# PEER experts on eight cores: v rows loaded once a core, in the last tile that names them

## The chip, the cores and the metric

One Trainium2 chip, all eight cores. Each core runs the same program on its own 32 of the 256 tokens, and no core waits for another. The time is that of the slowest core in device microseconds (us). PE is the matmul engine (TensorE), PEld its weight loads, DVE the vector engine, ACT ScalarE, POOL GpSimd, SP the queue that issues the plain loads.

## What is computed

One layer: a gMLP group and a latent attention, mixed by `w_out`, and then the part that the change touches, retrieval of single-neuron experts, on the normed x:

```python
def retrieve(xblk):
    t = xblk.shape[0]
    q = (xblk @ w_q).reshape(t, PEER_HEADS, 2, PEER_D_HALF)
    s = jnp.einsum('thpd,hpnd->thpn', q, subkeys).astype(jnp.float32)
    sv, si = lax.top_k(s, PEER_TOPK)
    cand = (sv[:, :, 0, :, None] + sv[:, :, 1, None, :]).reshape(t, PEER_HEADS, PEER_TOPK * PEER_TOPK)
    cand_id = (si[:, :, 0, :, None] * PEER_N_KEYS + si[:, :, 1, None, :]).reshape(t, PEER_HEADS, PEER_TOPK * PEER_TOPK)
    top_s, top_pos = lax.top_k(cand, PEER_TOPK)
    experts = jnp.take_along_axis(cand_id, top_pos, axis=-1)
    g = jax.nn.softmax(top_s, axis=-1).astype(xblk.dtype)
    u = u_tab[experts]
    a = jax.nn.gelu(jnp.einsum('thkd,td->thk', u, xblk))
    vv = v_tab[experts]
    return jnp.einsum('thk,thkd->td', g * a, vv)
```

Here 8 heads each pick 16 of 16384 experts for a token; a row of `u_tab` or `v_tab` is 2048 float32, 8 KB. A core's 32 tokens make 32 x 8 x 16 = 4096 picks.

## The kernel before

All weights come through a ring of 14 slots of 128 x 2048 float32 (1.049 MB). SP loads the weights in the order of their use. The last are the query weights `w_pq`, 16 query tiles (`query_tile`, two to a load), 8 for each **half** of the heads. After a half's 8 tiles PE turns the queries (`turn_retrieval`) and takes the key scores; DVE finds the 16 best of 128 twice, the 16 best of 256 sums and the expert numbers (`top_keys`, `top_pairs`, `expert_of_pairs`); one matmul lays the picks out (`spread_picks`) and DVE writes them as `idx`, another lays out the softmax gates (`spread_gates`). Half 0's picks are made while half 1's query tiles still run.

The 4096 picks of a core are 32 **tiles** of 128 rows, 16 to a half; a tile holds the picks of two tokens and four heads. POOL issues one indirect DMA, a **gather**, for each tile of u and of v, in the order of the list `GATHERS` (u 0, u 1, v 0, u 2, v 1, ...), 64 in all. Each waits for its half's `idx` and for the ring slot of the gather 14 places ahead of it (`freed`): a u slot is free when DVE has taken that tile's dots, a v slot when PE has used it. POOL works in order, so whatever waits holds back all gathers after it.

For a tile n PE writes the two tokens' x rows over 128 partitions into four PSUM banks (`spread_tokens`, L960), DVE multiplies the u rows with them and sums (L677, one instruction of 2048 columns, `dots`), ACT takes the gelu (L449), DVE makes a 32-wide coefficient row for each partition (`coefficients`, L670), and PE adds coefficient times v row into a bank (L978). PE can write the next tile's tokens only after the dot has read the banks. The last v tile comes in three pieces (`PIECES`, L353), each multiplied (L984), added (L688) and stored by itself.

The lines that count:

```python
GATHERS = [("u", 0)] + [g for n in range(TILES) for g in ([("u", n + 1)] if n + 1 < TILES else []) + [("v", n)]]
...
                pool.wait_ge(S["idx_ready"], half + 1)

                pool.wait_ge(*freed(G0 + g - SLOTS))
```

## Time and profile before

| what | before |
|---|---|
| median of 3 runs | 409.97 us (409.94 to 410.89) |
| the profiled execution's own time | 409.25 us |
| its span, first to last instruction, slowest core (6) | 407.5 us (the eight cores 403.6 to 407.5) |
| moved by DMA on core 6 | 133.81 MB, mean 328 GB/s |
| of that the gathers | 67.11 MB |
| busy: PE, DVE, POOL, ACT | 65%, 38%, 17%, 9% of the span |

Busy shares are averages over stages with different limits. A stage is read from the slices of the span, from windows of it, and from what each engine waited for there. PE's share counts matmuls in a pipeline, not work at its peak. PEclk is the clock granted to PE as a part of 2.4 GHz. All times in the rows are from the start of core 6's span.

### The profile page before, as it was taken

To read this page: it belongs to the slowest core of one execution; us is meant where nothing else is said; L and a number is where in the kernel's file an instruction comes from. 1 tells how busy PE (TensorE), PEld (TensorE's weight loads), DVE (VectorE), ACT (ScalarE), POOL (GpSimd) and SP (SyncE) were. 2 spreads that over 40 slices of the span, in tenths; PEclk is the share of its full clock that TensorE was granted. 3 is DMA by queue.
4 is the path that set the end of the run, shared out by engine and by line. 5 is a ranking of instruction groups with operands and counts; after the bars stand their busy time and mean duration, and the time that the engine had idled before them with its cause. 6 is when DMAs were issued, how large, how long until landed. Compare 5 with 4: busy or idle time off the path is not lost. (4 is left out here: it accounts for less than half of the span.)

```text
span 407.5 us, 3606 instructions; the slowest of 8 cores (403.6 to 407.5 us)
## 1 busy us (share of the span) xinstructions
PE 264.1 (65%) x1447; PEld 88.8 (22%) x1447; DVE 153.2 (38%) x255; ACT 38.5 (9%) x90; POOL 71.1 (17%) x87
## 2 busy tenths in 40 slices
PE   3989699999975545564650485546555565574554
PEld 1445364463321102122220111101101011011011
DVE  2280344400041002547208557743433434435334
ACT  2320332220030000002011000000000000000000
POOL 1000200000030000000570045532323223240000
PEclk9999699989998665868655569985565555655555
DMA  7999999999999999999999999999999999999992
GB/s 202 324 319 352 340 347 347 343 348 330 339 343 328 325 348 347 343 343 345 330 299 346 343 347 337 340 342 345 323 319 351 335 343 343 340 343 337 329 335 97
DMA packets 16600, 133.81 MB, mean 328 GB/s; under 512 B 1988, under 2 KB 2628, under 8 KB 5064
## 3 DMA queue, kind: packets, MB, share of 16 engines
q0 software_dynamic: 9376, 67.11, 48.6%
q1 hardware_dynamic: 7208, 66.48, 48.1%
q8 instruction: 11, 0.18, 0.2%
q14 instruction: 5, 0.04, 0.1%
HBM read 133.32 MB, written 0.26 MB: 328 GB/s over the span
## 5 line engine op out<-in xcount | busy, mean ns | idle before, releaser
L677 DVE CUSTOM_DVE_ANT_0 sq<-ring,psum 128x2048 f32<-128x2048 f32 x32 | 73.2, 2288 | 82.7 <-DMA ring<-in_peer_u,idx 72.2
L960 PE MATMUL psum<-xt,ht 96*128 96x512 bf16 x128 | 51.6, 547 | 72.0 <-DVE dot L677 71.6
L978 PE MATMUL psum<-ring,coef 128*32 128x512 f32 x248 | 53.3, 947 | 3.7 <-DMA ring<-in_peer_v,idx 3.6
L357 POOL DMA_INDIRECT ring<-in_peer_u,idx x32 | 30.2, 943 | 111.4 <-DVE idx L653 77.0
L357 POOL DMA_INDIRECT ring<-in_peer_v,idx x31 | 29.0, 936 | 72.9 <-PE psum L978 51.8
L960 PEld LDWEIGHTS psum<-xt,ht 96*128 96x128 bf16 x128 | 12.5, 119 | 131.8 <-DVE dot L677 117.2
L701 PE MATMUL psum<-ring,xt 128*32 128x256 f32 x256 | 25.0, 554 | 20.2 <-DMA ring<-in_w_pq 20.0
L838 PE MATMUL psum<-ring,ht 128*128 128x512 f32 x64 | 32.8, 637 | 0.0
L701 PE MATMUL psum<-ring,mixt 128*32 128x512 f32 x128 | 22.1, 833 | 14.7 <-DMA ring<-in_w_out 14.7
L449 ACT ACTIVATE dot_act<-dot 128x1 f32<-128x1 f32 x32 | 6.5, 203 | 174.5 <-DVE dot L677 174.5
L723 PE MATMUL psum<-ring,ht 128*128 128x320 f32 x64 | 22.7, 479 | 0.0
L701 PE MATMUL psum<-ring,ht 128*32 128x128 f32 (+1 forms) x256 | 17.4, 345 | 3.3 <-DMA ring<-in_w_lat 3.2
L701 PEld LDWEIGHTS psum<-ring,xt 128*32 128x32 f32 x256 | 10.2, 148 | 32.8 <-DMA ring<-in_w_pq 21.2
L465 DVE CUSTOM_DVE_ANT_0 sq<-sq 128x1024 f32<-128x1024 f32 x1 | 3.5, 3491 | 34.8 <-ACT sq L423 34.8
L838 PEld LDWEIGHTS psum<-ring,ht 128*128 128x128 f32 x64 | 11.4, 198 | 13.6 <-issue 13.6
L670 DVE TENSOR_SCALAR coef<-patterns,dot_act,gates 128x32 f32<-128x32 f32 x32 | 9.6, 300 | 10.9 <-DVE dot L677 10.2
L577 DVE TENSOR_TENSOR x<-psum,x_quad 128x512 f32<-128x512 f32 x1 | 0.7, 691 | 32.5 <-PE psum L701 32.5
L723 PEld LDWEIGHTS psum<-ring,ht 128*128 128x128 f32 x64 | 11.3, 197 | 6.2 <-issue 3.9
L978 PEld LDWEIGHTS psum<-ring,coef 128*32 128x32 f32 x248 | 6.0, 133 | 26.6 <-issue 21.2
L701 PEld LDWEIGHTS psum<-ring,mixt 128*32 128x32 f32 x128 | 4.5, 134 | 28.7 <-DMA ring<-in_w_out 15.4
L701 PEld LDWEIGHTS psum<-ring,ht 128*32 128x32 f32 x256 | 5.1, 110 | 24.5 <-issue 17.2
L337 POOL TENSOR_TENSOR ws<-ws,consts 128x256 f32<-128x256 f32 x1 | 0.7, 722 | 55.7 <-DMA ws<-in_ws 55.7
(196 smaller groups left out, 194.5 us busy)
## 6 DMA issues: line engine op xcount, KB each, us to landing
...
ring<-in_w_ukv SPq DMA_DIRECT2D x2, 1024.0 KB, 26.6
...
```

Source lines behind the costliest of these rows:

```text
L337: G.tensor_tensor(ws[:, :, :], ws[:, :, :], repeat(const("causal"), HEADS), ALU.mult).then_inc(S["ws_masked"], 1)
L357: G.indirect_dma_start(ring[:, (G0 + g) % SLOTS, :], None, d["peer_" + what], bass.IndirectOffsetOnAxis(idx[:, half, pair:pair + 1], 0)).t ...
L449: A(dot_act[:, n:n + 1], dot[:, n:n + 1], ACT.Gelu_apprx_tanh).then_inc(S["acts"], 1)
L465: return V.tensor_tensor_reduce(junk_, x, x, 1.0, 0.0, ALU.mult, ALU.add, st[:, cols])
L577: V.tensor_tensor(x2[:, :], bank[2], x_quad[:, :], ALU.add).then_inc(S["x2_done"], 1)
L670: V.tensor_scalar(coef[:, n % 2, :], patterns[:, a:a + T], dot_act[:, n:n + 1], gates[:, half, pair:pair + 1], ALU.mult, ALU.mult).then_in ...
L677: V.tensor_tensor_reduce(junk, ring[:, use % SLOTS, :], psum[:, 4:8, :].rearrange("p b n -> p (b n)"), 1.0, 0.0, ALU.mult, ALU.add, dot[:, ...
L701: ins = MM(psum[T * j:T * (j + 1), b, 0:width], stationary, moving[:, j * width:(j + 1) * width], start=first, stop=last)
L723: ins = MM(bank[1 + b][:, 0:KVC], ht[:, k, b * P:(b + 1) * P], w[:, a * LAT + Q_RANK:(a + 1) * LAT], start=k == 0, stop=k == KD - 1)
L838: MM(bank[4 + m], ht[:, k, 0:P], w[:, GW + m * QC:GW + (m + 1) * QC], start=k == 0, stop=k == KD - 1)
L960: ins = MM(bank[4 + j], pick_row[0:PARTS * T, n % PAIRS].rearrange("p a n -> p (a n)"), x_rows[0:PARTS * T, QC * j:QC * (j + 1)], start=Tr ...
L978: ins = MM(psum[T * j:T * (j + 1), 2, :], coef[:, n % 2, :], w[:, :, j, :], start=n == 0, stop=n == TILES - 2)
```

## The change

On the chip each core builds a 128 x 128 table, one field for each expert number, which holds a code of the last tile (and partition) that picks this expert. The number is split in i = number / 128 and j = number mod 128. `one_hots` (DVE) makes for each tile a one-hot row of i and one of j, the second scaled by the tile's code, as bf16; `tabulate` (PE) multiplies them into the table, one bank for each half, and turns the one-hots of i; ACT copies these out; `copy_predicated` merges the two halves. For a group of four tiles `look_up` (PE) then reads the rows i of the table and `look` (DVE) picks field j out of them, and `place_block` (DVE) compares the code found with the tile's own, for blocks of 4, 12 and 16 tiles. Where a later tile is named, `idx_v` gets a number beyond the bound, and the v gather, which now has a bounds check, leaves this row out. The coefficient of such a pick must go to the row in the later tile: ACT makes `shares`, DVE marks the place (`mark_places`), PE carries it over (`spread_coefficients`) and DVE adds it to `coefs` (`collect`). Two rows of the same expert in one tile are both loaded.

The order of the gathers is now u 0 to u 11, then v 0, u 12, v 1, u 13, ... and v 20 to v 31 at the end. A v gather waits for `idx_v_ready` in place of `idx_ready`. A dot is taken in two halves of 1024 columns, and PE may write half of the next tile's tokens after the first. The tiles that only the early stages use now share one piece of SBUF (`early`) with the new ones, which changes no instruction there.

Taking out v rows is done by what the data hold. For the given inputs the reference's picks, laid out in these tiles, name 460 of core 6's 4096 v rows again in a later tile (460 to 516 over the cores), by v tile from 0 on: 26, 27, 27, 23, 15, 24, 24, 33, 28, 12, 19, 17, 12, 15, 20, 7, 18, 14, 21, 15, 10, 8, 7, 8, 8, 5, 6, 6, 2, 3, 0, 0.

```diff
+LAG = 12
+GROUP = 4
+BLOCKS = [(0, 4), (4, 16), (16, TILES)]
+CODE0, CODE_STEP, CODE_HALF = 64 << 7, 12 << 7, 1 << 15
+ABSENT = NKEYS * NKEYS
...
-GATHERS = [("u", 0)] + [g for n in range(TILES) for g in ([("u", n + 1)] if n + 1 < TILES else []) + [("v", n)]]
+GATHERS = [("u", n) for n in range(LAG)] + [g for n in range(TILES) for g in [("v", n)] + ([("u", n + LAG)] if n + LAG < TILES else [])]
...
+                if what == "u":
+                    pool.wait_ge(S["idx_ready"], half + 1)
+                else:
+                    pool.wait_ge(S["idx_v_ready"], 1 + [a <= tile < b for a, b in BLOCKS].index(True))
...
+                elif what == "v":
+                    G.indirect_dma_start(ring[:, (G0 + g) % SLOTS, :], None, d["peer_v"], bass.IndirectOffsetOnAxis(idx_v[:, tile:tile + 1], 0),
+                                         bounds_check=ABSENT - 1, oob_is_err=False).then_inc(rows_in[g % SLOTS], 16)
...
+                for g in range(half * GROUP, (half + 1) * GROUP):
+                    act.wait_ge(S["turned_mm"], g + 1)
+                    A(turned_i[:, GROUP * g:GROUP * (g + 1), :].rearrange("p g n -> p (g n)"), bank[(7, 2)[g % 2]], ACT.Copy).then_inc(S["turned_out"], 1)
+                act.wait_ge(S["table_mm"], half + 1)
+                A((table, table1)[half], bank[5 + half][:, 0:NKEYS], ACT.Copy).then_inc(S["table_out"], 1)
...
-                A(dot_act[:, n:n + 1], dot[:, n:n + 1], ACT.Gelu_apprx_tanh).then_inc(S["acts"], 1)
+                A(dot_act[:, n:n + 1], dot[:, 1, n:n + 1], ACT.Gelu_apprx_tanh, bias=dot[:, 0, n:n + 1]).then_inc(S["acts"], 1)
+                act.wait_ge(S["acts"], n + 1)
+                A(coef[:, n % 2, :], token_gates[:, n, :], ACT.Copy, scale=dot_act[:, n:n + 1]).then_inc(S["coef_set"], 1)
+                act.wait_ge(S["coef_set"], n + 1)
+                act.wait_ge(S["tiles_hot"], 1 + [a <= n < b for a, b in BLOCKS].index(True))
+                if n >= 2:
+                    act.wait_ge(S["shares_mm"], n - 1)
+                for a in range(2):
+                    ins = A(shares[:, n % 2, n:TILES, a], hot_tile[:, n, n:TILES], ACT.Copy, scale=coef[:, n % 2, a:a + 1])
+                ins.then_inc(S["shares_ready"], 1)
...
+            def one_hots(half):
+                V.tensor_scalar(eij[:, 0, :], idx[:, half, :], 7, None, ALU.logical_shift_right)
+                step(V.tensor_scalar(eij[:, 1, :], idx[:, half, :], NKEYS - 1, None, ALU.bitwise_and))
+                step(V.tensor_copy(eijf[:, half, :, :], eij[:, :, :]))
+                if half:
+                    dve.wait_ge(S["table_mm"], half)
+                    dve.wait_ge(S["turned_mm"], half * GROUP)
+                own = own_bits[:, 0, :].bitcast(F32)
+                for m in range(PAIRS):
+                    n = half * PAIRS + m
+                    V.tensor_scalar(hot_i[:, m, :], key_count[:, :], eijf[:, half, 0, m:m + 1], None, ALU.is_equal)
+                    ins = V.tensor_scalar(hot_j[:, m, :], key_count[:, :], eijf[:, half, 1, m:m + 1], own[:, n:n + 1], ALU.is_equal, ALU.mult)
+                    if m % GROUP == GROUP - 1:
+                        ins.then_inc(S["hot_ready"], 1)
...
+            def look(g):
+                dve.wait_ge(S["look_mm"], g + 1)
+                for a in range(GROUP):
+                    n = g * GROUP + a
+                    ins = V.scalar_tensor_tensor(looks[:, a, :], key_count[:, :], eijf[:, n // PAIRS, 1, n % PAIRS:n % PAIRS + 1],
+                                                 bank[0][:, a * P:(a + 1) * P], ALU.is_equal, ALU.mult, accum_out=code[:, n:n + 1])
+                ins.then_inc(S["looked"], 1)
+                dve.wait_ge(S["looked"], g + 1)
...
+            def place_block(b):
+                ns = slice(*BLOCKS[b])
+                width = ns.stop - ns.start
+                step(V.tensor_scalar(found[:, 0, ns], code[:, ns].bitcast(U32), 16, None, ALU.logical_shift_right))
+                step(V.tensor_scalar(found[:, 1, ns], found[:, 0, ns], 3 << 7, None, ALU.bitwise_and))
+                step(V.copy_predicated(found[:, 0, ns], found[:, 1, ns], own_bits[:, 1, ns]))
+                step(V.tensor_tensor(place[:, 0, ns], found[:, 0, ns], own_code[:, ns], ALU.not_equal))
+                idx_flat = idx[:, :, :].rearrange("p a n -> p (a n)")
+                ins = V.scalar_tensor_tensor(idx_v[:, ns], place[:, 0, ns], float(ABSENT), idx_flat[:, ns], ALU.mult, ALU.add)
+                if b == len(BLOCKS) - 1:
+                    step(ins)
+                    for i, (a, n) in enumerate(PIECES):
+                        ins = V.tensor_scalar(idx_last[:, i:i + 1], idx_v[:, TILES - 1:TILES], float(4 // n), float(a // n), ALU.mult, ALU.add)
+                ins.then_inc(S["idx_v_ready"], 1)
+                V.tensor_scalar(found[:, 1, ns], found[:, 0, ns], P - 1, None, ALU.bitwise_and)
+                step(V.tensor_scalar(found[:, 0, ns], found[:, 0, ns], 7, None, ALU.logical_shift_right))
+                step(V.tensor_copy(place[:, :, ns], found[:, :, ns]))
+                V.tensor_tensor(hot_tile[:, ns, :], over(place[:, 0, ns], TILES), repeat(tile_code[:, :], width), ALU.is_equal).then_inc(S["tiles_hot"], 1)
...
+            def mark_places(n):
+                V.tensor_scalar(hot_place[:, n % 2, :], key_count[:, :], place[:, 1, n:n + 1], None, ALU.is_equal).then_inc(S["places_hot"], 1)
+            def collect(n):
+                pair = n % PAIRS
+                dve.wait_ge(S["shares_mm"], n + 1)
+                at = coefs[:, n:TILES, 2 * pair:2 * pair + 2]
+                V.tensor_tensor(at, bank[SHARE_BANKS[n % 2]][:, 0:2 * (TILES - n)].rearrange("p (r a) -> p r a", a=2), at, ALU.add).then_inc(S["coef_ready"], 1)
...
+            dve.wait_ge(S["table_out"], HALVES)
+            V.copy_predicated(table, table1.bitcast(mybir.dt.uint16), table1).then_inc(S["table_ready"], 1)
+            look(0)
+            place_block(0)
+            dve.wait_ge(S["coefs_set"], 1)
...
-                dve.wait_ge(S["xb_ready"], n + 1)
-                V.tensor_tensor_reduce(junk, ring[:, use % SLOTS, :], psum[:, 4:8, :].rearrange("p b n -> p (b n)"),
-                                       1.0, 0.0, ALU.mult, ALU.add, dot[:, n:n + 1]).then_inc(S["dots"], 1)
+                for a in range(2):
+                    dve.wait_ge(S["xb_ready"], 2 * n + a + 1)
+                    cs = slice(a * D // 2, (a + 1) * D // 2)
+                    V.tensor_tensor_reduce(junk[:, cs], ring[:, use % SLOTS, cs], psum[:, 4 + 2 * a:6 + 2 * a, :].rearrange("p b n -> p (b n)"),
+                                           1.0, 0.0, ALU.mult, ALU.add, dot[:, a, n:n + 1]).then_inc(S[("first_dots", "dots")[a]], 1)
+                dve.wait_ge(S["first_dots"], n + 1)
                 dve.wait_ge(S["dots"], n + 1)
-                coefficients(n)
+                if n >= 2:
+                    collect(n - 2)
+                mark_places(n)
+                if n < 2 * GROUP - 1:
+                    look(n + 1)
+                if n == GROUP - 2:
+                    place_block(1)
+                if n == 2 * GROUP - 2:
+                    place_block(2)
+            collect(TILES - 2)
+            collect(TILES - 1)
...
+            def tabulate(half):
+                for g in range(half * GROUP, (half + 1) * GROUP):
+                    pe.wait_ge(S["hot_ready"], g + 1)
+                    if g == 0:
+                        pe.wait_ge(S["x_rows_set"], 1)
+                    if g >= 2:
+                        pe.wait_ge(S["turned_out"], g - 1)
+                    for a in range(GROUP):
+                        m = (g * GROUP + a) % PAIRS
+                        ins = MM(bank[5 + half][:, 0:NKEYS], hot_i[:, m, :], hot_j[:, m, :], start=m == 0, stop=m == PAIRS - 1)
+                    if g % GROUP == GROUP - 1:
+                        ins.then_inc(S["table_mm"], 1)
+                    for a in range(GROUP):
+                        m = (g * GROUP + a) % PAIRS
+                        ins = MM(bank[(7, 2)[g % 2]][:, a * P:(a + 1) * P], hot_i[:, m, :], ident16[:, :], start=True, stop=True)
+                    ins.then_inc(S["turned_mm"], 1)
+            def look_up(g):
+                if g == 0:
+                    pe.wait_ge(S["table_ready"], 1)
+                    pe.wait_ge(S["turned_out"], HALVES * GROUP)
+                else:
+                    pe.wait_ge(S["looked"], g)
+                for a in range(GROUP):
+                    ins = MM(bank[0][:, a * P:(a + 1) * P], turned_i[:, g * GROUP + a, :], table, start=True, stop=True)
+                ins.then_inc(S["look_mm"], 1)
...
-                if n == N_Q // 2 + 3:
+                if n == N_Q // 2 + 6:
+                    tabulate(0)
                     spread_gates(0)
             turn_retrieval(1)
             key_scores(1)
             spread_picks(1)
+            tabulate(1)
             spread_gates(1)
...
+            def spread_coefficients(n):
+                pe.wait_ge(S["shares_ready"], n + 1)
+                pe.wait_ge(S["places_hot"], n + 1)
+                MM(bank[SHARE_BANKS[n % 2]][:, 0:2 * (TILES - n)], hot_place[:, n % 2, :], shares[:, n % 2, n:TILES, :].rearrange("p r a -> p (r a)"),
+                   start=True, stop=True).then_inc(S["shares_mm"], 1)
...
+            look_up(0)
+            for n in range(TILES):
+                spread_tokens(n)
+                if n < 2 * GROUP - 1:
+                    look_up(n + 1)
+                if n >= 2:
+                    spread_coefficients(n - 2)
+                if n >= LAG:
+                    add_rows(n - LAG)
+            for n in range(TILES - LAG, TILES):
+                add_rows(n)
+                if n < TILES - LAG + 2:
+                    spread_coefficients(n + LAG - 2)
```

GpSimd's queue from the first gather on, before:

```order
L357 DMA ring<-in_peer_u,idx 128x2048 [waits w_used,idx_ready] x2
L357 DMA ring<-in_peer_v,idx 128x2048 [waits w_used,idx_ready]
L357 DMA ring<-in_peer_u,idx 128x2048 [waits w_used,idx_ready]
...
L357 DMA ring<-in_peer_v,idx 128x2048 [waits dots,idx_ready]
L357 DMA ring<-in_peer_u,idx 128x2048 [waits dots,idx_ready]
L357 DMA ring<-in_peer_v,idx 128x2048 [waits v_used,idx_ready]
```

and now (after the rows shown, v and u alternate with waits on `dots` for twelve gathers):

```order
L383 DMA ring<-in_peer_u,idx 128x2048 [waits w_used,idx_ready] x12
L380 DMA ring<-in_peer_v,idx_v 128x2048 [waits w_used,idx_v_ready]
L383 DMA ring<-in_peer_u,idx 128x2048 [waits w_used,idx_ready]
L380 DMA ring<-in_peer_v,idx_v 128x2048 [waits dots,idx_v_ready]
L383 DMA ring<-in_peer_u,idx 128x2048 [waits dots,idx_ready]
...
L380 DMA ring<-in_peer_v,idx_v 128x2048 [waits v_used,idx_v_ready]
```

Of the 14 gathers that wait for no dot, 14 needed only half 0's picks before; now 12 do.

PE between the last two query tiles and the first token spread; `early` is the one-hots and the table. Before:

```order
L701 MATMUL psum<-ring,xt 32x256 [waits slot_in4]
L701 MATMUL psum<-ring,xt 32x256 x7
L701 MATMUL psum<-ring,xt 32x256 [waits slot_in4]
L701 MATMUL psum<-ring,xt 32x256 x7
L898 MATMUL psum<-patterns,xt 128x128 [waits qs_out]
...
L917 MATMUL psum<-patterns,picks 128x16 [waits idx_ready,picks_ready]
L926 MATMUL psum<-patterns,picks 128x16 [waits gates_set,x_rows_set,gates_ready]
L960 MATMUL psum<-xt,ht 128x512 [waits gates_set,x_rows_set,pick_row_set]
```

and now (the group L1061, L1066 stands four times at each place):

```order
L815 MATMUL psum<-ring,xt 32x256 [waits slot_in4]
L815 MATMUL psum<-ring,xt 32x256 x7
L1061 MATMUL psum<-early 128x128 [waits x_rows_set,hot_ready]
L1061 MATMUL psum<-early 128x128 x3
L1066 MATMUL psum<-ident,early 128x128 x4
...
L1040 MATMUL psum<-patterns,picks 128x16 [waits x_rows_set,gates_ready]
L815 MATMUL psum<-ring,xt 32x256 [waits slot_in4]
...
L1031 MATMUL psum<-patterns,picks 128x16 [waits idx_ready,picks_ready]
L1061 MATMUL psum<-early 128x128 [waits turned_out,hot_ready]
...
L1077 MATMUL psum<-early 128x128 [waits table_ready,gates_set,turned_out,x_rows_set,pick_row_set]
```

Half 0's table stands between query tiles 14 and 15, half 1's between the picks and the first look-up, which is ahead of the first token spread.

DVE from the first dot on, before:

```order
L677 ISA sq,dot<-ring,psum 128x2048 [waits xb_ready,rows_in0,gates_set]
L677 ISA dot 128x1
L670 TENSOR_SCALAR coef<-patterns,dot_act,gates 128x32 [waits acts,dots]
L677 ISA sq,dot<-ring,psum 128x2048 [waits xb_ready,rows_in1]
```

and now, for tile 3:

```order
L779 ISA sq,dot<-ring,psum 128x1024 [waits xb_ready,rows_in3]
L779 ISA dot 128x1
L779 ISA sq,dot<-ring,psum 128x1024 [waits xb_ready]
L779 ISA dot 128x1
L765 TENSOR_TENSOR ht<-psum,ht 128x31x2 [waits shares_mm,dots,first_dots]
L758 TENSOR_SCALAR early<-key_count,early 128x128
L704 SCALAR_TENSOR_TENSOR sq,early<-key_count,early,psum 128x128 [waits look_mm]
L704 SCALAR_TENSOR_TENSOR sq,early<-key_count,early,psum 128x128 x3
L779 ISA sq,dot<-ring,psum 128x1024 [waits xb_ready,rows_in4,looked]
```

The look instructions (L704) stand behind the dots of tiles 0 to 6; a block of place instructions comes after those of tiles 2 and 6.

## Rows read from the trace of the kernel before

**Rows 1.** The page: DMA share and GB/s in 40 slices, and the gather queue.
```profile
DMA  7999999999999999999999999999999999999992
GB/s 202 324 319 352 340 347 347 343 348 330 339 343 328 325 348 347 343 343 345 330 299 346 343 347 337 340 342 345 323 319 351 335 343 343 340 343 337 329 335 97
...
q0 software_dynamic: 9376, 67.11, 48.6%
```
**Rows 2.** The page: the chain that ended last, by engine and by line.
```profile
DMA 10%; PE 2%; issue 0%; DVE 0%; POOLq 0%
DMA ring<-in_peer_v,idx 10%; PE psum L978 1%; PE psum L960 0%; PE psum L984 0%; DVE xn L688 0%; POOLq L350 0%
```
**Rows 3.** The page's costliest group: busy, mean ns, idle before it, releaser.
```profile
L677 DVE CUSTOM_DVE_ANT_0 sq<-ring,psum 128x2048 f32<-128x2048 f32 x32 | 73.2, 2288 | 82.7 <-DMA ring<-in_peer_u,idx 72.2
```
**Rows 4.** Windows: us, busy of each engine, granted clock, DMA share, GB/s.
```profile
core 6: us, PE busy (x) PEld busy (x) DVE busy (x) ACT busy (x) POOL busy (x), PEclk, DMA share, GB/s
...
206.00:238.00 32.00, 14.14 (x74) 4.79 (x74) 17.17 (x51) 3.24 (x8) 7.53 (x9) 0.50 1.00 337
238.00:403.00 165.00, 95.30 (x360) 17.31 (x364) 75.62 (x90) 6.08 (x30) 46.84 (x50) 0.63 0.97 330
```
**Rows 5.** Timeline of GpSimd: gathers 1, 14 and 15 of 64.
```profile
196.20 1.15 POOL L357 DMA_INDIRECT ring<-in_peer_u,idx  x1 [77.03 <-DVE idx L653]
...
212.56 0.94 POOL L357 DMA_INDIRECT ring<-in_peer_u,idx  x1 [0.31 <-issue]
230.03 0.94 POOL L357 DMA_INDIRECT ring<-in_peer_v,idx  x1 [16.54 <-DVE dot L677]
```
**Rows 6.** Timeline of all engines: start, us, what, idle before and releaser.
```profile
206.03 3.64 PE L701 MATMUL psum<-ring,xt 128*32 128x256 f32 x32 [4.47 <-DMA ring<-in_w_pq]
...
213.06 0.49 DVE L604 MAX8 sv<-sq 128x8 f32<-128x128 f32 x2 [14.74 <-ACT sq L442]
...
223.07 0.17 DVE L653 CAST idx<-psum 128x16 uint32<-128x16 f32 x1
...
224.92 1.87 PE L960 MATMUL psum<-xt,ht 96*128 96x512 bf16 x4 [0.36 <-DVE gates L659]
...
226.96 2.29 DVE L677 CUSTOM_DVE_ANT_0 sq<-ring,psum 128x2048 f32<-128x2048 f32 x1 [2.19 <-PE psum L960]
229.18 0.08 DVE L677 DVE_READ_ACCUMULATOR2_ANT dot<- 128x1 f32 x1
...
231.35 2.29 DVE L677 CUSTOM_DVE_ANT_0 sq<-ring,psum 128x2048 f32<-128x2048 f32 x1 [1.45 <-PE psum L960]
...
235.53 1.94 PE L978 MATMUL psum<-ring,coef 128*32 128x512 f32 x8
```
**Rows 7.** Groups by line and shape: xcount, busy us, mean ns, idle before.
```profile
L670 DVE TENSOR_SCALAR coef<-patterns,dot_act,gates 128x32 f32<-128x32 f32 x32 | 9.6, 300 | 10.9 <-DVE dot L677 10.2 <-ACT dot_act L449 0.7
...
L571 DVE SCALAR_TENSOR_TENSOR oa<-oa,gains,u 128x128 f32<-128x128 f32 x2 | 0.6, 349 | 0.0
...
L626 DVE TENSOR_SCALAR gate<-top 128x16 f32<-128x16 f32 x2 | 0.5, 236 | 0.1
...
L504 DVE TENSOR_SCALAR cq<-cq,rr 128x128 f32<-128x128 f32 x1 | 0.3, 287 | 0.0
...
L432 ACT ACTIVATE sq<-x 128x512 f32<-128x512 f32 x1 | 0.6, 631 | 30.3 <-DVE x L577 30.3
...
L881 PE MATMUL psum<-patterns,x 128*128 128x128 f32 x4 | 1.1, 434 | 0.8 <-DVE x L577 0.8
```
**Rows 8.** Timeline of the vector engine: small instructions one after another.
```profile
218.90 0.17 DVE L631 TENSOR_SCALAR ij<-pos 128x16 uint32<-128x16 uint32 x1
218.98 0.17 DVE L632 TENSOR_SCALAR ij<-pos 128x16 uint32<-128x16 uint32 x1
219.06 0.17 DVE L633 CAST sif<-si 128x32 f32<-128x32 uint32 x1
219.27 0.18 DVE L634 CAST ijf<-ij 128x32 f32<-128x32 uint32 x1
```

108 lines of the change are left out of this document (58 added, 50 removed).

## The prediction

> **What bounds the kernel now.** I began with the slices of the span. From the second slice to the last but one the 16 DMA engines are busy at nine tenths or more and move 299 to 352 GB/s, while no compute engine comes near that share over the second half [rows 1]. The chain that ended last says the same: its longest piece by far is the wait for the last v rows to land [rows 2]. The costliest groups then show that the vector engine, which takes the dots, spends 72.2 of its 82.7 us of idle time on u rows still in flight [rows 3]. So bytes set the end: the gather queue carries 67.11 MB, 64 gathers of 128 x 8192 B = 1.049 MB, and from 238 to 403 us the core receives 330 GB/s, one gather in 3.18 us [rows 1, 4]. After the last landing only the last tile's products, one addition and the stores are left, and the change keeps these.
>
> The second thing to see is what covers the handover from weights to gathers. The last query weights are in at 206.03. The next picks (half 1) are ready at 223.07 + 0.17 = 223.2, and the first dot starts at 226.96 [rows 6]. Over these 20 us DMA never pauses [rows 4], because 14 gathers, one for each ring slot, were issued between 196.20 and 212.56. The fifteenth goes out at 230.03, as soon as dot 0 has freed a slot [rows 5]. How much was left by then? 165 us at 330 GB/s are 54.5 MB, so about 12.6 MB, 12 gathers, are in by 238 to 239; I take **238.5**. Fourteen would last to 245. The reserve was 15 us.
>
> **What it removes.** A v row named again in a later tile is skipped. I counted the picks that the reference makes for the given inputs: on core 6, the core shown, 460 of the 4096 v rows are named again (460 to 516 over the eight cores), 166 of them in v tiles 0 to 6, none in the last tile. 460 x 8192 B = 3.77 MB, at 330 GB/s **11.4 us**. That is the whole gain. It holds if a skipped row costs the DMA engines nothing. No row here shows a masked gather: I take zero, and the other end is the full price of a row, no gain. The masked issue itself on gpsimd took 0.94 us unmasked [rows 5], against 3.18 us of transfer, so even twice that is hidden.
>
> **What it adds at the handover.** Now only 12 gathers (u 0 to 11) may go before the first v gather, and that one needs the table of both halves. Everything behind it on gpsimd's queue, u 12 first, waits too. I follow the chain to the first v gather.
> - Half 0's table: 32 bf16 matmuls of 128 columns and their weight loads, between query tiles 14 and 15, where PE already is on the path from the weights (206.03) to the picks (223.2). Four fp32 turns of the same size took 1.1 us, 0.27 each; the four 512-column bf16 matmuls took 1.87, so a quarter of one is 0.12 [rows 6, 7]. Between them I take 0.2: 6.4 us (3.7 to 8.8). The gate spread (0.6) comes there too. Picks at **230.2**. The granted clock is 0.50 in this stretch [rows 4], the lower level, 1.2 GHz.
> - One-hots of half 1: 32 vector instructions of 128 bf16 columns. Small ones start 0.08 us apart [rows 8]; a 128-column one with one pointer lasts 0.29 and one more pointer adds some 0.06 (0.30 for the 32-column one with two) [rows 7]. Bounds 2.7 and 10.2 us, I take 7.0, and 0.5 for the three before: 237.7. The half-0 ones stand in the vector engine's idle stretch before 213.06 [rows 6] and cost nothing; without that cover they would cost the same 7.
> - PE's last group 1.6, ScalarE's copies of 512 (0.63 [rows 7]) and 128 columns with their handoffs 1.1: 240.4. The merge 0.3, four look-up matmuls 0.9, four reading instructions 1.4, five dependent small ones at 0.21 (219.06 to 219.27 [rows 8]) 1.1: first v gather at **244.1**.
> - Four more small instructions, 0.9: first dot at **245.0** instead of 226.96.
>
> So DMA runs dry at 238.5 and gather 12 comes 5.6 us late. That alone would be half of the gain.
>
> **What it adds to the dots.** Gathers 14 to 25 each need a slot freed by dots 0 to 11, and no v slot frees before PE adds v tile 0, which stands behind dot 11 in its order. Before, each dot set free two slots (its own and a v tile's) every 4.4 us (226.96 to 231.35, [rows 6]). Now each frees one. The period of a dot: two halves of 1024 columns, 2.29 + 0.08 + one more start and read, 2.47. The two waits 0.1, collecting 0.25, marking 0.22 (128 columns), and for the first seven tiles four look instructions. A 128 x 128 one of that kind lasted 0.35 [rows 7] and starts overlap a little; with the handoff 1.4. Together **4.45** with look (3.6 to 5.2), **3.05** without (2.8 to 3.5). The bigger blocks of place instructions after tiles 2 and 6 add 2.2 + 2.8. PE needs 1.9 for the tokens, 0.8 for the look-up and 0.6 for the coefficients in that time and stays behind cover, ScalarE with four instructions near 0.2 as well. Halving the dot gives back the 1.45 us that each dot waited for PE before (the start at 231.35, [rows 6]), which is in the 4.45 already. So
> dot 0 ends at 247.5; dot 11 at 247.5 + 7 x 4.45 + 4 x 3.05 + 5.0 = **295.9**.
> Then the rest of the token spread 0.9, coefficients 0.6, v tile 0 on PE 1.94, the issue 0.94 and about 1 to the first bytes: gather 26 flows at **301.3**. From there on each period frees two slots and DMA is full again.
>
> **The sum.** Between 238.5 and 301.3, 62.8 us, gathers 12 to 25 move 14 x 1.049 MB less 166 rows, 13.32 MB, 40.4 us of work. Idle: 22.4 us. Saved: 11.4. Net +11.0 on the profiled execution's own 409.25 (span 407.5): **420.3**. That execution lies 0.7 under the median of the runs, 409.97, which is within what a measurement can tell (about 0.3%, 1.2 us). With every term at its low end dot 11 ends at 278.4 and the time is 402.8; with every one at its high end 312.4 and 436.8. The two sides cancel if dot 11 ends at 284.9.
>
> The Trainium skill (VectorE: DVE Perf Modes, section on the TRN2 errata, and its tier table) gives a vector instruction 58 cycles plus its columns over the mode's factor, 120 from PSUM, and four columns a cycle for bf16 scalar operations. An estimate by that page: one-hots 3.0 us, the 28 looks behind dots 0.37 us a tile cheaper, in all 6.6 us less, 413.7. The trace agrees with it only on the small ones' distance (80 ns); the 128-column one's 287 ns is over twice what it gives. Everything else here stands without it.
>
> **Rivals.**
> 1. *The handover is shorter and the skipped bytes win (406.0; faster).* The place is the vector engine from the half-1 picks to dot 11: 60 small instructions there. If they keep nearly the 0.08 us distance [rows 8], the first dot starts at 236 and a period is 3.8 with look and 3.0 without: dot 11 ends at 236 + 2.5 + 26.6 + 12.0 + 4.5 = 281.6, the idle time is 8.1 and the net -3.3, 406.0. It decides where dot 11 ends before 284.9. For it: small vector instructions overlap at 0.08. Against: pointers and PSUM sources lasted 0.24 to 0.35 [rows 7]. With no gap at all, 397.9 is the floor.
> 2. *A skipped row takes its DMA time anyway.* Then nothing is saved and the idle time is 62.8 - 44.5 = 18.3: 427.6. Nothing in the trace speaks to it; the queue's megabytes would.
> 3. *The gap is longer*: PE at 1.2 GHz with weight loads in series, one-hots at full duration, periods above 5: around 432.
>
> **How the numbers follow.** Forecast, a starved handover of 14 to 31 us of idle (412 to 429): 0.62. Rival 1 (398 to 408): 0.17. Rival 2: 0.06. Rival 3 (429 to 437): 0.10. The last 0.05 is for a balance within 0.3%. Faster by over 0.3%: 0.17; within 0.3%: 0.05; slower by over 0.3%: 0.62 + 0.06 + 0.10 = 0.78. Range 404 to 431: it cuts the fast end of rival 1 and most of rival 3.
>
> **What would show it.** Right: DMA share well under one in a stretch from about 238 to 300, the wait of gpsimd's v and u issues on dots there; first v issue near 244; dots 4 to 5 us apart for seven tiles; gather queue 63.3 MB. Tail as before. Wrong: the slices full at the handover (rival 1), or 67.1 MB in the queue (rival 2), or a first dot before 238. If the periods are right but DMA later runs faster than 330 GB/s, the sum is too high by 1 us for each 1% of that.

## The result and the profile after

| | before | after |
|---|---|---|
| median of the runs, us | 409.96 (409.62 to 410.89) | 417.86 (416.89 to 419.82) |
| ratio of the undisturbed runs | 1 | 1.0168, 95% interval 1.0143 to 1.0192 |
| profiled execution, us (span) | 409.25 (407.5, core 6) | 416.89 (415.1, core 1) |
| spans of cores 0 to 3, us | 403.6 to 405.2 | 410.8 to 415.1 |
| spans of cores 4 to 7, us | 404.4 to 407.5 | 406.5 to 409.0 |

The change makes the kernel slower by 1.7%. In some executions one die runs slower whatever the kernel; the ratios leave these out, the medians keep them. The slowest core is another one now, and the two dies, alike before, lie 5.7 us apart. That second difference is in no step of the prediction. The page of after, core 1: DMA and GB/s in 40 slices of 10.4 us, then the packets and the gather queue.

```profile
DMA  7999999999999999999999919757999999999994
GB/s 206 312 321 344 337 343 341 336 343 332 344 346 335 328 345 347 336 338 347 317 331 340 325 29 309 277 196 238 324 334 349 339 341 340 334 341 326 328 342 185
DMA packets 16606, 129.98 MB, mean 313 GB/s; under 512 B 2464, under 2 KB 3104, under 8 KB 5540
...
q0 software_dynamic: 9376, 63.22, 45.2%
```

Against [rows 1], four of the five slices from 238.7 to 290.6 us have lost DMA time, the first nearly all of it (29 GB/s; the second, at 309, hardly any); outside them the line is as full as before. The gather queue carries 63.22 MB in place of 67.11: rows named again are not moved. Its packets are still 9376, but 476 more in the whole kernel are under 512 B (2464, before 1988): what a skipped row leaves behind is a tiny packet.

The same page, chain and costliest groups: the tail is the v rows as before [rows 2]; the dots wait 28.2 us for u rows where they waited 72.2 [rows 3]; the issue of the v gathers, now 995 ns each, waits 29.5 us for `idx_v`.

```profile
DMA ring<-in_peer_v,idx_v 9%; PE psum L1127 1%; DVE sq L779 0%; PE psum L1106 0%; DVE x L798 0%; DVE xn L802 0%; PE psum L1116 0%; DVEq L116 0%; POOLq L380 0%; DVE dot L779 0%; POOLq L372 0%
...
L779 DVE CUSTOM_DVE_ANT_0 sq<-ring,psum 128x1024 f32<-128x1024 f32 x64 | 75.7, 1216 | 32.0 <-DMA ring<-in_peer_u,idx 28.2
...
L383 POOL DMA_INDIRECT ring<-in_peer_u,idx x32 | 30.2, 944 | 106.4 <-DVE idx L742 73.8
L380 POOL DMA_INDIRECT ring<-in_peer_v,idx_v x31 | 30.9, 995 | 82.0 <-DVE idx_v L718 29.5
```

The timeline of GpSimd on core 1 is the starved handover gather by gather: the twelfth, the first v gather, and then each one behind a dot.

```profile
209.65 0.94 POOL L383 DMA_INDIRECT ring<-in_peer_u,idx  x1 [0.27 <-issue]
214.38 0.94 POOL L383 DMA_INDIRECT ring<-in_peer_u,idx  x1 [3.79 <-remote]
244.86 1.00 POOL L380 DMA_INDIRECT ring<-in_peer_v,idx_v  x1 [29.54 <-DVE idx_v L718]
246.13 0.94 POOL L383 DMA_INDIRECT ring<-in_peer_u,idx  x1 [0.27 <-issue]
247.87 1.00 POOL L380 DMA_INDIRECT ring<-in_peer_v,idx_v  x1 [0.80 <-DVE dot L779]
251.66 0.93 POOL L383 DMA_INDIRECT ring<-in_peer_u,idx  x1 [2.79 <-DVE dot L779]
255.61 1.00 POOL L380 DMA_INDIRECT ring<-in_peer_v,idx_v  x1 [3.02 <-DVE dot L779]
261.42 0.94 POOL L383 DMA_INDIRECT ring<-in_peer_u,idx  x1 [4.81 <-DVE dot L779]
```

The 3.02 and 4.81 are where a block of places stands between two dots. On core 6, the core that the prediction modelled, the first v gather goes out 7.4 us earlier:

```profile
210.34 0.94 POOL L383 DMA_INDIRECT ring<-in_peer_u,idx  x1 [0.31 <-issue]
237.49 1.00 POOL L380 DMA_INDIRECT ring<-in_peer_v,idx_v  x1 [26.21 <-DVE idx_v L718]
```

Windows of after, core 1 and then core 6 (us, busy of each engine, granted clock, DMA share, GB/s):

```profile
238.00:292.00 54.00, 37.37 (x124) 14.66 (x125) 50.10 (x178) 16.02 (x52) 13.55 (x14) 0.50 0.66 212
...
238.00:284.00 46.00, 32.26 (x94) 11.78 (x94) 44.19 (x148) 14.68 (x49) 12.62 (x14) 0.50 0.77 248
```

The vector engine is busy 50.10 of 54 us: it is what the gathers wait for. At 330 GB/s core 1 lost 54 x (1 - 212/330) = 19.3 us and core 6 46 x (1 - 248/330) = 11.4. By the tiny packets 476 rows were skipped on core 1, 11.8 us, and 456 on core 6, 11.3 us. So core 6 should come out even: it came 1.5 us after its 407.5 in the profile of before, and 3.6 after 405.4, its median in the next seven runs of that kernel. Core 1 should be 7.5 us late: it came 11.5 after its 403.6 in the profile of before, and 9.7 after 405.4, its median in the same seven. The account leaves 2 to 4 us open on each.

The step that had no term is on core 1 between 208 and 214 us. Timeline of after, core 1, TensorE in half 0's table (32 matmuls that follow one another on core 6 from 207.43 to 210.84):

```profile
208.05 0.50 PE L1061 MATMUL psum<-early 128*128 128x128 bf16 x3
...
209.19 0.28 PE L1061 MATMUL psum<-early 128*128 128x128 bf16 x1 [0.64 <-issue]
...
211.36 0.26 PE L1066 MATMUL psum<-ident,early 128*128 128x128 bf16 x1 [1.89 <-issue]
...
212.10 0.29 PE L1066 MATMUL psum<-ident,early 128*128 128x128 bf16 x1 [0.48 <-issue]
...
213.62 0.63 PE L1061 MATMUL psum<-early 128*128 128x128 bf16 x4
...
213.89 0.60 ACT L473 ACTIVATE early<-psum 128x512 bf16<-128x512 f32 x1 [21.06 <-PE psum L1066]
```

The profile shows nothing that these matmuls wait for but the engine's own issue; ScalarE and GpSimd (its 214.38 above, "remote") are held in the same stretch. All of cores 0 to 3 show it, none of cores 4 to 7. It is in the kernel before, too. GpSimd of core 1, kernel before:

```profile
206.63 0.94 POOL L357 DMA_INDIRECT ring<-in_peer_u,idx  x1 [0.27 <-issue]
211.56 0.93 POOL L357 DMA_INDIRECT ring<-in_peer_v,idx  x1 [4.00 <-remote]
```

There the reserve of 14 gathers hid it; core 6, from which the rows ahead of the prediction were read, has no such row. I call it **the stop**.

On core 6 the unbroken table did something else that the prediction had no term for. Windows of before and then after, core 6:

```profile
211.00:216.00 5.00, 1.08 (x16) 0.60 (x16) 2.80 (x17) 0.76 (x2) 1.89 (x3) 0.50 0.98 316
...
207.00:210.00 3.00, 3.00 (x32) 2.40 (x24) 0.00 (x0) 1.20 (x2) 2.39 (x3) 0.50 0.99 320
211.00:216.00 5.00, 2.10 (x35) 0.94 (x34) 1.68 (x11) 1.88 (x5) 0.28 (x1) 1.00 0.99 331
```

TensorE was busy without a break from 205.57 on, and behind that its granted clock stands at 1.00 (2.4 GHz) where before it stayed at 0.50: the last 16 query matmuls took 1.07 us, on core 1, where the clock stayed at 0.50, 1.94.

### The profile page after: what moved, and what is told of

Same layout as the page of the kernel before. It is cut to its first block and busy times, and to the rows that moved or that the text cites. A ratio compares the mean times of both kernels' runs of the same rounds, so it can differ in the third digit from the quotient of the medians.

```text
span 415.1 us, 4440 instructions; the slowest of 8 cores (406.5 to 415.1 us)
## 1 busy us (share of the span) xinstructions
PE 286.0 (69%) x1607; PEld 110.8 (27%) x1607; DVE 186.3 (45%) x518; ACT 72.3 (17%) x196; POOL 74.5 (18%) x93
## 2 busy tenths in 40 slices
DMA packets 16606, 129.98 MB, mean 313 GB/s; under 512 B 2464, under 2 KB 3104, under 8 KB 5540
## 3 DMA queue, kind: packets, MB, share of 16 engines
q0 software_dynamic: 9376, 63.22, 45.2%
## 5 line engine op out<-in xcount | busy, mean ns | idle before, releaser
L779 DVE CUSTOM_DVE_ANT_0 sq<-ring,psum 128x1024 f32<-128x1024 f32 x64 | 75.7, 1216 | 32.0 <-DMA ring<-in_peer_u,idx 28.2
L1106 PE MATMUL psum<-xt,ht 96*128 96x512 bf16 x128 | 56.2, 538 | 36.7 <-DVE dot L779 30.8
L1127 PE MATMUL psum<-ring,ht 128*32 128x512 f32 x248 | 49.1, 875 | 13.6 <-DMA ring<-in_peer_v,idx_v 13.6
L380 POOL DMA_INDIRECT ring<-in_peer_v,idx_v x31 | 30.9, 995 | 82.0 <-DVE idx_v L718 29.5
L1106 PEld LDWEIGHTS psum<-xt,ht 96*128 96x128 bf16 x128 | 8.5, 107 | 86.0 <-DVE dot L779 73.0
L481 ACT ACTIVATE dot_act<-dot 128x1 f32<-128x1 f32 x32 | 9.4, 295 | 95.3 <-DVE dot L779 88.6
L1116 PEld LDWEIGHTS psum<-early 128*128 128x128 f32 x64 | 17.1, 281 | 10.0 <-issue 7.2
L489 ACT ACTIVATE early<-early,coef 128x32 f32<-128x32 f32 (+31 forms) x64 | 16.3, 302 | 1.0
L952 PEld LDWEIGHTS psum<-ring,ht 128*128 128x128 f32 x64 | 11.5, 200 | 14.0 <-issue 14.0
L1116 PE MATMUL psum<-early 128*128 128x64 f32 (+31 forms) x64 | 14.1, 307 | 0.0
L1127 PEld LDWEIGHTS psum<-ring,ht 128*32 128x32 f32 x248 | 6.1, 128 | 28.8 <-issue 21.7
L815 PEld LDWEIGHTS psum<-ring,ht 128*32 128x32 f32 x256 | 5.3, 113 | 26.3 <-issue 19.0
```

What stands on the lines that cost most here:

```text
L380: G.indirect_dma_start(ring[:, (G0 + g) % SLOTS, :], None, d["peer_v"], bass.IndirectOffsetOnAxis(idx_v[:, tile:tile + 1], 0), bounds_chec ...
L481: A(dot_act[:, n:n + 1], dot[:, 1, n:n + 1], ACT.Gelu_apprx_tanh, bias=dot[:, 0, n:n + 1]).then_inc(S["acts"], 1)
L489: ins = A(shares[:, n % 2, n:TILES, a], hot_tile[:, n, n:TILES], ACT.Copy, scale=coef[:, n % 2, a:a + 1])
L779: V.tensor_tensor_reduce(junk[:, cs], ring[:, use % SLOTS, cs], psum[:, 4 + 2 * a:6 + 2 * a, :].rearrange("p b n -> p (b n)"), 1.0, 0.0, A ...
L815: ins = MM(psum[T * j:T * (j + 1), b, 0:width], stationary, moving[:, j * width:(j + 1) * width], start=first, stop=last)
L952: MM(bank[4 + m], ht[:, k, 0:P], w[:, GW + m * QC:GW + (m + 1) * QC], start=k == 0, stop=k == KD - 1)
```

## The experiments

The kernel before was timed anew beside each set; the ratio is to that one.

| run | us, median | ratio to before, 95% |
|---|---|---|
| all_rows | 424.01 | 1.0349 (1.0297 to 1.0402) |
| lag14 | 416.55 | not taken; after: 417.86 |
| late_looks | 410.01 | not taken; before: 410.13 there |
| early_table | 418.03 | 1.0232 (1.0183 to 1.0281) |
| whole_dots | 426.64 | 1.0418 (1.0381 to 1.0456) |
| before_halves | 409.0 | 1.0003 (0.999 to 1.0016) |
| before_hold4 | 419.91 | 1.0255 (1.0219 to 1.0291) |
| dve_copies | 411.68 | 1.006 (1.0037 to 1.0083) |
| paced3 | 406.53 | 0.9953 (0.9933 to 0.9973) |
| paced3_lag14 | 409.37 | 1.0005 (0.9974 to 1.0035) |
| after_flow3 | 411.35 | 1.0061 (1.0046 to 1.0075) |
| flow3 | 402.02 | 0.9839 (0.9822 to 0.9857) |

**Theory:** two blocks of work of the vector engine (the chain to the first v gather, then slow dot steps) starve the gather queue. **Rivals:** the skipped rows save nothing; the reserve of 12 in place of 14 is the loss; and, once the dies were seen apart, the stop.

### What a skipped row is worth

```diff
-ins = V.scalar_tensor_tensor(idx_v[:, ns], place[:, 0, ns], float(ABSENT), idx_flat[:, ns], ALU.mult, ALU.add)
+ins = V.scalar_tensor_tensor(idx_v[:, ns], place[:, 0, ns], 0.0, idx_flat[:, ns], ALU.mult, ALU.add)
```

> The changed kernel, but every v row is loaded: the table, the waits and the order of the gathers stay, and only the number beyond the bound is no longer written (the coefficients of a repeated pick still go to the later tile, so the extra rows are multiplied by zero). Theory (a handover in which the DMA engines stand idle, and a skipped row that costs nothing): the rows of v tiles 0 to 6 fall into idle time and are free, the other 294 of core 6 are 2.41 MB at 330 GB/s, 7.3 us: 417.9 + 7.3 = 425 us, and 67.1 MB in the gather queue. Rival (a skipped row takes its time anyway): 417.9 us, no change.

Measured 424.01, with 67.11 MB in the queue again. Skipping saves 6.1 us by the medians and 7.4 by the ratios (1.0349 and 1.0168), where 7.3 was expected; all the bytes at 330 GB/s would be 11.3 to 11.8. The rest falls into the dry stretch, where a saved byte shortens nothing: on core 6, 166 of the 460 rows belong to v tiles 0 to 6.

### The reserve, or the pace of the dots

```diff
-LAG = 12
+LAG = 14
```

> The changed kernel with LAG 14 in place of 12: u runs 14 tiles ahead, so 14 gathers go before the first v gather. Theory (what counts is when dot LAG-1 ends, as v slots are free only then; by that moment 14 gathers after the reserve are moved in any case): two more dots at 2.8 us against two more gathers at 3.1 us, -0.7 us: 417.2. Rival (the reserve at the handover is too short, and each gather more in it fills 3.1 us): 417.9 - 6.2 = 411.7 us.

Measured 416.55. The two more gathers left early (213 to 218 us), but the ring has 14 slots in both, so the one that follows waits for dot 0 and the 26th for dot 11, as in after. A longer reserve moves the dry stretch and hardly shortens it.

```diff
+LOOK_AFTER = {0: 1, 1: 2, 2: 3, 12: 4, 13: 5, 14: 6, 15: 7}
-                if n < 2 * GROUP - 1:
-                    look(n + 1)
+                if n in LOOK_AFTER:
+                    look(LOOK_AFTER[n])
-                if n == 2 * GROUP - 2:
+                if n == TILES // 2 - 1:
                     place_block(2)
```

(TensorE's look-ups move with the looks.)

> The changed kernel with the looks 4 to 7 (the codes of tiles 16 to 31) and their block of place instructions behind the dots of tiles 12 to 15 instead of 3 to 6. Theory (the pace of the dots up to tile 11 sets the loss): 4 looks of 1.1 us (dots 3.9 us apart with a look and 2.8 without, in the trace of the change) and a block of 2.6 us leave the stretch: dot 11 ends 7 us earlier, 417.9 - 7.0 = 410.9 us. Rival (the reserve is what is short, not the pace): the first v gather and dot 0 stay where they are, so no change, 417.9.

Measured 410.01: dot 11 of core 1 ends at 281.5 in place of 290.0, 7.1 of it by shorter steps and the rest because half 1's picks came earlier in that execution. 7.9 us come back for moving 16 reading instructions and one block by some tiles. No work went away: the pace of the dots makes this loss.

```diff
-                for a in range(2):
-                    dve.wait_ge(S["xb_ready"], 2 * n + a + 1)
-                    cs = slice(a * D // 2, (a + 1) * D // 2)
...
+                dve.wait_ge(S["xb_ready"], n + 1)
+                V.tensor_tensor_reduce(junk, ring[:, use % SLOTS, :], psum[:, 4:8, :].rearrange("p b n -> p (b n)"),
+                                       1.0, 0.0, ALU.mult, ALU.add, dot[:, 1, n:n + 1]).then_inc(S["dots"], 1)
```

(TensorE's token spread waits and signals once a tile again, and the gelu takes one sum.)

> The kernel after with the dots undone to one instruction of 2048 columns (TensorE may refill the token banks only after the whole of it), the rest as it is. If the halves are what makes a dot step 2.78 us long without a look and 3.9 with one, the whole dot waits for TensorE's four matmuls each time: 3.3 to 4.0 without and 4.4 to 5.0 with a look, dot 11 ends 5 to 8 us later than 290.0 on core 1, and the kernel takes 423 to 426 us. Rival: the vector engine's looks, marks and collects hide TensorE's refill whatever the dot's form, the step stays 2.8 to 3.9, and the time stays at 417.9 or falls by the 0.2 us or so that a second instruction costs per tile.

Measured 426.64. Timeline of whole_dots, vector engine of core 2: a whole dot waits for TensorE to refill the token banks each time, the row of [rows 6] come back.

```profile
284.88 2.29 DVE L776 CUSTOM_DVE_ANT_0 sq<-ring,psum 128x2048 f32<-128x2048 f32 x1 [1.65 <-PE psum L1101]
...
289.27 2.29 DVE L776 CUSTOM_DVE_ANT_0 sq<-ring,psum 128x2048 f32<-128x2048 f32 x1 [1.66 <-PE psum L1101]
```

A step is 4.4 us without a look, a little above what was expected, and 4.4 with one, which hides under the refill. In halves it is 2.8 and 3.9. So the halves are worth 8.8 us here by the medians, 10 by the ratios (1.0418 and 1.0168). The halves put into the kernel before:

> The kernel before with only the dots in two halves. In the kernel before dots wait for the DMA (70 us of their idle time), not the DMA for dots, since 14 gathers lie ahead. So 410.0 us within 0.3 per cent. Rival: shorter dot steps let the ring refill sooner and so lessen a gap at the handover that the slices hide: 408 to 409.

Measured 409.0 against 408.82, no change. Half a dot pays only where dots pace the gathers.

### What a gap costs by itself

```diff
                 pool.wait_ge(*freed(G0 + g - SLOTS))
+                if g == 12:
+                    pool.wait_ge(S["dots"], 4)
```

(in the kernel before)

> The kernel before, where the thirteenth gather waits for the fourth dot as well. It measures what a gap in the gather queue costs by itself, with nothing else of the change there. On the slower die (cores 0 to 3) the picks of half 1 come at 225 to 227, the fourth dot ends 12 to 14 us later, and the twelve gathers ahead last until 238.5, so the queue is dry for about 2 to 5 us. Theory, a gap costs its length one to one: 412 to 415 us. Rival, the end hides it (the last gathers catch up at a higher rate): 410.0.

Measured 419.91, more than either theory, since I had put the fourth dot too early: the held gather left at 247.1 on core 1 and 242.8 on core 5. Counted from the records of the gather queue against before_halves, thirteen gathers' bytes were in 11.5 us later on core 1 (252.0, 240.5) and 8.3 later on core 5, and the last bytes 9.7 and 6.4 us later. So a gap in this queue came back at the end at about eight tenths of its length (0.84 and 0.77).

### The stop

```diff
-                if n == N_Q // 2 + 6:
+                if n == N_Q // 2 + 5:
                     tabulate(0)
                     spread_gates(0)
```

> The changed kernel with half 0's table and gate spread after query tile 13 instead of 14, in the 3 us in which PE waits there for the last query weights. Theory: the 3.4 us of the table's matmuls and 0.5 of the gates leave the way from the weights to half 1's picks; everything up to dot 11 comes 3.9 us earlier: 414.0 us. If the pause of about 4 us that the four cores of one die show inside these matmuls goes with them, 410. Rival (the table's matmuls are covered): no change, 417.9.

Measured 418.03, a miss. Cores 4 to 7 gained (402.9 to 406.2, in after 406.5 to 409.0), cores 0 to 3 did not. Timeline of early_table, core 3: TensorE waits for ScalarE's copy, which the first half of the table had made possible ten microseconds before.

```profile
202.66 0.61 PE L1066 MATMUL psum<-ident,early 128*128 128x128 bf16 x4
214.14 0.59 PE L1061 MATMUL psum<-early 128*128 128x128 bf16 x4 [10.87 <-ACT early L473]
...
213.40 1.09 ACT L473 ACTIVATE early<-psum 128x512 bf16<-128x512 f32 x2 [20.76 <-remote]
```

Was it ScalarE alone? In dve_copies, on top of late_looks and early_table, the vector engine makes half 0's copies.

```diff
+                if half == 0:
+                    for g in range(GROUP):
+                        dve.wait_ge(S["turned_mm"], g + 1)
+                        V.tensor_copy(turned_i[:, GROUP * g:GROUP * (g + 1), :].rearrange("p g n -> p (g n)"), bank[(7, 2)[g % 2]]).then_inc(S["turned_out"], 1)
+                    dve.wait_ge(S["table_mm"], 1)
+                    V.tensor_copy(table, bank[5][:, 0:NKEYS]).then_inc(S["table_out"], 1)
                 dve.wait_ge(S["gates_mm"], half + 1)
```

> The kernel after, with three moves: looks 4 to 7 and the second block of places behind dots 12 to 15 (as in late_looks, 410.0 us), half 0's table one query tile earlier (as in early_table, which left the slower die where it was), and half 0's copies of turned one-hots and table on VectorE, which idles there, in place of ScalarE. On cores 0 to 3 of every kernel so far ScalarE starts nothing between about 193 and 211 to 214 us, and in early_table TensorE waited 10.9 us for its copy. Theory A, ScalarE alone is held on that die: without it half 0's table is done by 206 on all cores, half 1's picks are ready on cores 0 to 3 at 225 to 228 in place of 228.3 to 231.8, dots start 3 to 4 us earlier there and the kernel takes 406 us. Theory B, every engine of that die is held until 211 to 214: TensorE's own instructions stop in the middle of the table or of query tile 14, picks stay at 228 to 232 and the time stays at 410.

Measured 411.68, and the stop is there in all of these engines: theory B. Timeline of dve_copies, core 1:

```profile
205.13 0.27 PE L1074 MATMUL psum<-ident,early 128*128 128x128 bf16 x1 [1.92 <-issue]
...
211.94 1.29 DVE L754 CAST early<-psum 128x512 bf16<-128x512 f32 x2 [8.90 <-remote]
...
212.58 0.94 POOL L384 DMA_INDIRECT ring<-in_peer_u,idx  x1 [3.84 <-remote]
```

On core 1 the vector engine has no row from 203.04 on, TensorE none from 205.40 and GpSimd none from 208.74: they fall silent one after another and resume within a microsecond (TensorE at 212.78, behind the vector engine's copy). On cores 0 and 3 the vector engine and GpSimd do the same, on core 2 the vector engine alone: GpSimd had all twelve out first, the last at 209.38. TensorE waits for the copy there. Spans: cores 0 to 3 407.2 to 409.6, cores 4 to 7 395.7 to 399.6. On all four cores the vector engine resumes 16.1 to 16.9 us behind half 0's picks, 15.7 to 16.4 behind the first gather. This led to the last question: do the gathers bring it on?

(in dve_copies)

```diff
                 pool.wait_ge(*freed(G0 + g - SLOTS))
+                if g == 3:
+                    pool.wait_ge(S["gates_set"], 1)
```

> The kernel of dve_copies (411.7 us; cores 4 to 7 in 396 to 400, cores 0 to 3 in 407 to 410), where only three u gathers are issued when half 0's picks are ready, and the fourth waits until half 0's gates are set. In dve_copies VectorE, TensorE and GpSimd of cores 0 to 3 all stopped within some microseconds after the first gather and resumed 16.1 to 16.9 us behind half 0's picks (at 211.1 to 214.1). Theory, it is the number of gathers queued that holds them: with three in the queue half 0's table and gates are done by about 207 on all eight cores, the fourth gather follows, the stretch dry between is 0 to 2 us, half 1's picks come at 221 to 225 everywhere, and the kernel takes 402 to 405 us. Rival, the first gathers alone bring it on, or it has nothing to do with them: gates of half 0 on cores 0 to 3 are set at 214 to 216 as before, the fourth gather waits for that, the queue is dry for 4 to 6 us, picks of half 1 stay at 230 to 232, and the kernel takes 412 to 417 us.

Measured 406.53, ratio 0.9953, a little faster than the kernel before. Cores 0 to 3 lost the stop (picks of half 1 at 218.7 to 221.0, spans 395.2 to 398.2). On cores 4 to 7, where nine gathers now went out back to back from 207.8, something like it appeared; timeline of paced3, core 5:

```profile
216.01 0.38 ACT L471 ACTIVATE sq<-psum 128x256 f32<-128x256 f32 x1 [4.57 <-remote]
```

> The kernel of paced3 with fourteen u gathers ahead of the first v gather in place of twelve. lag14 brought 1.3 us over the kernel after, where the pace of the dots set gather 26. With the stop gone (theory of paced3) the table of half 1 and the first v gather come at 233 to 237, before or about when twelve gathers end, so two more ahead should bring little: 401 to 405 us. Under the rival of paced3 the two more gathers cover part of a late first v gather, and it takes 411 to 416 us.

Measured 409.37, a miss. With fourteen issued back to back cores 4 to 7 had half 1's picks at 224.8 to 230.6 (paced3: 222.7 to 226.2). More gathers queued go with a longer stop there; one trace doesn't settle it.

```diff
                 pool.wait_ge(*freed(G0 + g - SLOTS))
+                if 3 <= g < 12:
+                    pool.wait_ge(*landed(G0 + g - 3))
```

(after_flow3 has these lines in the kernel after; flow3 has them in dve_copies.)

> The kernel after with that pacing alone (gathers 3 to 11 each wait for the landing of the gather three before; looks, table and copies as in after). It prices the stop on cores 0 to 3 within the 417.9 us. Theory: half 1's picks on cores 0 to 3 come at 222 to 225 as on cores 4 to 7 in place of 228 to 232, their spans fall from 411 to 415 to the 406.5 to 409 of the other die, and the kernel takes 410 to 412 us; the rest of the loss is the change's own. Rival: the first v gather is not what sets the end of those cores, 416 to 418 us.

Measured 411.35; the spans of cores 0 to 3 are 405.3 to 408.6 and those of cores 4 to 7 408.5 to 409.9, so the slow die is the slow die no more. By the ratios (1.0168 and 1.0061) pacing the gathers gives back 1.1%, 4.4 us, which is what the stop costs the changed kernel as it was timed, and the rest of the change costs 0.6%, 2.5 us.

> The kernel of dve_copies, where gathers 3 to 11 each wait until the gather three before them has landed, so that no more than three are queued at a time until the twelve are out (paced3 held only the fourth until half 0's gates; it freed cores 0 to 3 of the stop, while on cores 5 and 6, say, ScalarE still stood 4.6 us from 211.5 on, with nine gathers issued back to back from 207.8). Theory, the engines are held while many gathers are queued: no stop on any core, half 1's picks at 218 to 222 on all eight, all spans in 395 to 400 as on the undisturbed die of dve_copies and of paced3, and the kernel takes 399 to 403 us. Rival, the stop comes once per core on one of the dies whatever the depth of the queue: one die stays at 402 to 404 and the kernel takes 406. Second rival, three queued are too few to keep the DMA busy: a gap of 0.5 us or more at each of nine gathers, 408 us or above.

Measured 402.02, ratio 0.9839 (0.9822 to 0.9857): this version beats both kernels. Its page, slowest core, and its cores:

```profile
DMA  7999999999999999999999999999999999999992
GB/s 198 328 328 336 349 340 345 340 350 336 335 345 335 350 319 354 336 348 339 325 318 308 303 347 330 311 312 334 335 341 333 344 342 346 322 344 330 331 327 108
```

```profile
core 0: 396.3 us, clock 0.747
...
core 4: 399.4 us, clock 0.735
...
die 0 (median of its cores): 397.3 us, clock 0.739
die 1 (median of its cores): 397.5 us, clock 0.734
```

The dry stretch is gone (303 at least in a slice after the first). Timeline of flow3, GpSimd of core 4: the twelfth gather leaves only just ahead of the first v gather, and three queued are enough.

```profile
229.07 0.94 POOL L386 DMA_INDIRECT ring<-in_peer_u,idx  x1 [2.43 <-DMA ring<-in_peer_u,idx]
232.20 0.94 POOL L386 DMA_INDIRECT ring<-in_peer_u,idx  x1 [2.20 <-DMA ring<-in_peer_u,idx]
234.00 1.00 POOL L383 DMA_INDIRECT ring<-in_peer_v,idx_v  x1 [0.86 <-DVE idx_v L722]
```

Not tried: the same pacing in the kernel before. There the reserve hides the stop, but half 1's picks would come earlier as well, so how much of flow3's 1.6% the old kernel could have had is open.

## Why the prediction was right, and where it was off

The forecast was 420.3 (404 to 431), the median is 417.86: right in sign and range, and the handover is starved as it said. The size is mostly luck: the steps were costed too high on the core that they were worked out for, and a stop on the other die, which had no term, made up for it. Core 6 was to end 11.0 us later and ended 1.5 to 3.6 later; without the stop the whole kernel loses 2.5 us (after_flow3). One sign that the prediction named for being wrong came true on core 6, too: a first dot before 238 (237.3; on core 1, where half 1's picks come later, 244.7).

- **What bounds the kernel, and the saved bytes.** The tail is still DMA; 63.22 MB against 63.3. Skipped rows cost no DMA time that shows (all_rows). But the term of 11.4 us is worth 6.1 to 7.4 in this kernel, and the sum allowed for that by counting 166 rows' bytes less inside the dry stretch.
- **DMA dry at 238.5.** The near empty slice of core 1 begins at 238.7, and on both cores the DMA share falls between 237 and 240. Held. But the gap of 5.6 us ahead of gather 12 is core 1's alone: on core 6 the first v gather leaves at 237.5, and by 240 to 246 the DMA share is back at 1.01.
- **Half 0's table, 6.4 us.** It took 3.4 on core 6: 0.106 us for a matmul with its weight load, not 0.2. The quarter of the 512-column row (0.12) had been the right neighbour. This term was mis-sized by 3.0. Picks on core 6 at 224.6, not 230.2; on core 1, with the stop, at 232.0. The other 2.6 us on core 6: the weights came 0.5 earlier, the gate spread took 0.3, not 0.6, and the rest is mainly the clock, taken as 0.50 throughout and 1.00 from 211 to 216.
- **One-hots, 7.0 us.** 6.2: 0.165 and 0.225 us from start to start, where one lasts 0.25 and 0.31. Timeline of after, core 1:

```profile
232.54 0.25 DVE L694 TENSOR_SCALAR early<-key_count,early 128x128 bf16<-128x128 bf16 x1
232.71 0.31 DVE L695 TENSOR_SCALAR early<-key_count,early,own_bits 128x128 bf16<-128x128 bf16 x1
232.93 0.25 DVE L694 TENSOR_SCALAR early<-key_count,early 128x128 bf16<-128x128 bf16 x1
```

  The estimate of 3.0 us that was worked out from the Trainium skill (VectorE: DVE Perf Modes, the TRN2 errata and the tier table) is not borne out by the trace: it is 6.2.
- **First v gather at 244.1.** 237.5 on core 6, 6.6 earlier; 244.86 on core 1, which sets the time. From picks to first v gather it is 12.9 us on both, where the steps gave 13.9.
- **Dot steps of 4.45 and 3.05 us.** 3.9 and 2.78: seven steps 0.55 too long and four 0.27 too long, 4.9 us in all. With the picks this is the largest error of size. Timeline of after, core 1, one step with a look:

```profile
248.51 1.22 DVE L779 CUSTOM_DVE_ANT_0 sq<-ring,psum 128x1024 f32<-128x1024 f32 x1
...
249.66 1.22 DVE L779 CUSTOM_DVE_ANT_0 sq<-ring,psum 128x1024 f32<-128x1024 f32 x1
...
250.99 0.29 DVE L758 TENSOR_SCALAR early<-key_count,early 128x128 f32<-128x128 bf16 x1
251.19 0.34 DVE L704 SCALAR_TENSOR_TENSOR sq<-key_count,early,psum 128x128 f32<-128x128 bf16 x1
...
252.38 1.22 DVE L779 CUSTOM_DVE_ANT_0 sq<-ring,psum 128x1024 f32<-128x1024 f32 x1
```

  The four reading instructions stand 0.27 apart, 1.19 from the first to the next dot, not 1.4, and no handoff is added, since TensorE's look-up is ready in time. The second half of a dot starts 1.15 behind the first. The blocks of places came to about 2.0 and 2.4, forecast 2.2 and 2.8.
- **Dot 11 at 295.9.** 282.7 on core 6, 290.0 on core 1: 43.0 us from dot 0 to dot 11, forecast 48.4.
- **Idle 22.4 us, net +11.0.** Idle 11.4 and net +1.5 to +3.6 on core 6; 19.3 and +9.7 to +11.5 on core 1.
- **The ends 402.8 and 436.8.** The ranges shown move dot 11 by 14.0 us down and 12.7 up, while 278.4 and 312.4 take 17.5 and 16.5; the rest is in terms without a range of their own.
- **Rival 1 (first gather early, pace quick: 406.0).** Core 6 went its way nearly in full: first dot 237.3 (rival 236, forecast 245.0), dot 11 at 282.7 (281.6, 295.9). It still did not get faster. The point of decision, dot 11 before 284.9, was too late: with dot 11 at 278.8 to 283.5 (after_flow3) the kernel is still 0.6% slower, with 281.5 on core 1 (late_looks) it is level. Some 280 is nearer.
- **Rival 2 (a skipped row costs its DMA time)** fell with all_rows. **Rival 3 (a longer gap)** did not come: no step was longer than forecast. What made the gap long on core 1 was the stop.
